# Evicting a block of queries or keys before, not after, the split of a later weight piece

### What does this kernel compute?

```
def stick_breaking_mixer(xn, w_qkv, w_out):
    B, S, _ = xn.shape
    q, k, v = jnp.split(xn @ w_qkv, 3, axis=-1)
...
    q, k, v = heads(q), heads(k), heads(v)
    scale = SB_DIM ** -0.5
    outs = []
    for qb in range(S // SB_BLOCK):
        kn = (qb + 1) * SB_BLOCK
        qi = q[:, :, qb * SB_BLOCK:kn]
        z = jnp.einsum('bhtd,bhsd->bhts', qi, k[:, :, :kn]).astype(jnp.float32) * scale
...
        outs.append(jnp.einsum('bhts,bhsd->bhtd', att.astype(v.dtype), v[:, :, :kn]))
    o = jnp.concatenate(outs, axis=2).transpose(0, 2, 1, 3).reshape(B, S, D_MODEL)
    return o @ w_out
```

### What was edited?

In the loop over the eight blocks VectorE splits piece `A_QKV + i + 3` behind the eviction of block i, and not piece `A_QKV + i + 4` as before. The piece that follows the last eviction is `A_QKV + 10`; before, it stood between the evictions of blocks 6 and 7. The first turn of the loop splits nothing, since `A_QKV + 3` is split ahead of the loop. No other engine's list is changed.

```
                 ins.then_inc(qk_sb, 1)
-                if i + 1 < N_QK:
-                    split_lo(A_QKV + i + 1 + SPLITS)
+                if i:
+                    split_lo(A_QKV + i + SPLITS)
```

### What does the profiler show before the change?

The page is one execution under the profiler, slowest core; times in us unless marked ns, Lnnn a source line. Parts: engine busy times, 40 slices in busy tenths (PEclk is TensorE's granted clock), DMA queues, the critical chain, the costliest instruction groups (busy, mean ns, idle before and its releaser), DMA issues.

```text
span 1231.2 us, 16270 instructions
## 1 busy us (share of the span) xinstructions
PE 1159.7 (94%) x6555; PEld 855.3 (69%) x6555; DVE 664.6 (54%) x736; ACT 559.9 (45%) x638; POOL 49.4 (4%) x93
## 2 busy tenths in 40 slices
PE   5989899999999899899998999989999989999986
PEld 5979778888879776687736848548568358386351
DVE  4865655545455332698606758128577058474053
ACT  4772454344444465477406637127356056263041
POOL 8010000000000022000000000000000000000000
PEclk9999999999999899899999999999999999999999
DMA  9632159655554421388799999999999899998993
GB/s 318 185 103 71 57 184 364 217 181 185 182 170 150 141 75 67 105 302 312 259 411 413 411 414 413 391 413 414 411 403 405 343 413 412 412 414 329 416 409 131
DMA packets 116736, 351.07 MB, mean 285 GB/s; under 512 B 8136, under 2 KB 55280, under 8 KB 116656
## 3 DMA queue, kind: packets, MB, share of 16 engines
q1 hardware_dynamic: 115552, 347.11, 74.2%
q0 software_dynamic: 1104, 2.86, 0.7%
HBM read 348.89 MB, written 1.05 MB: 284 GB/s over the span
## 4 chain that ended last, share of the span: by engine, by line
PE 83%; DMA 6%; DVE 5%; ACT 3%; POOL 2%; issue 1%; POOLq 0%; DVEq 0%; ACTq 0%; SPq 0%
PE ps L571 19%; PE ps L573 19%; PE ps L572 19%; PE ps L1664 8%; PE ps L1685 6%; DMA arena_a<-in_o_moe_w_dram 3%; DMA arena_c<-in_o_moe_w_dram 3%; PE ps L1609 2%; PE ps L1646 2%; DVE all_lo L1842 2%; PE ps L1621 1%; PE ps L1318 1%; DVE u_act L2270 1%; POOL level L689 1%; PE ps L1526 1%
## 5 line engine op out<-in xcount | busy, mean ns | idle before, releaser
L1842 DVE TENSOR_TENSOR all_lo<-arena_c,all_hi 128x1408 fp32r<-128x1408 f32 (+1 forms) x120 | 170.8, 1448 | 216.5 <-ACT all_hi L831 216.5
L831 ACT ACTIVATE all_hi<-arena_c 128x1408 fp32r<-128x1408 f32 (+1 forms) x120 | 146.4, 1246 | 245.9 <-DMA arena_c<-in_o_moe_w_dram 200.9
L1842 DVE TENSOR_TENSOR all_lo<-arena_a,all_hi 128x1408 fp32r<-128x1408 f32 (+1 forms) x96 | 138.2, 1471 | 25.4 <-ACT all_hi L831 25.0
L571 PE MATMUL ps<-all_hi,xg_hi 128*128 128x512 f32 (+1 forms) x384 | 145.5, 379 | 2.9 <-ACT u_act L1080 2.9
L831 ACT ACTIVATE all_hi<-arena_a 128x1408 fp32r<-128x1408 f32 (+1 forms) x96 | 119.2, 1262 | 58.0 <-PE ps L573 35.4
L573 PE MATMUL ps<-all_hi,xg_lo 128*128 128x512 f32 (+1 forms) x384 | 144.2, 376 | 0.0
L572 PE MATMUL ps<-all_lo,xg_hi 128*128 128x512 f32 (+1 forms) x384 | 143.0, 372 | 0.0
L571 PE MATMUL ps<-all_hi,x_hi 128*128 128x512 f32 (+1 forms) x336 | 125.6, 374 | 5.1 <-ACT xn L920 2.4
L1835 DVE TENSOR_TENSOR all_lo<-arena_a,all_hi 128x2048 fp32r<-128x2048 f32 x40 | 91.4, 2290 | 61.3 <-ACT all_hi L824 61.3
L572 PE MATMUL ps<-all_lo,x_hi 128*128 128x512 f32 (+1 forms) x336 | 122.2, 364 | 0.0
L573 PE MATMUL ps<-all_hi,x_lo 128*128 128x512 f32 (+1 forms) x336 | 122.1, 363 | 0.0
(11 more groups left out here) (367 smaller groups left out, 1777.9 us busy)
## 6 DMA issues: line engine op xcount, KB each, us to landing
arena_c<-in_o_moe_w_dram SPq DMA_DIRECT2D x136, 704.0 KB, 10.1
arena_a<-in_o_moe_w_dram SPq DMA_DIRECT2D x120, 704.0 KB, 10.1
arena_c<-in_o_moe_w_dram SPq DMA_DIRECT2D x45, 1024.0 KB, 15.4
arena_a<-in_o_moe_w_dram SPq DMA_DIRECT2D x35, 1024.0 KB, 17.0
arena_c<-in_e_ffn_w_dram SPq DMA_DIRECT2D x36, 512.0 KB, 7.1
arena_a<-in_e_ffn_w_dram SPq DMA_DIRECT2D x30, 512.0 KB, 5.0
arena_a<-in_e_w_in_dram SPq DMA_DIRECT2D x24, 512.0 KB, 8.8
arena_a<-in_o_w_qkv_dram SPq DMA_DIRECT2D x12, 512.0 KB, 4.4
```

Of the source, the lines that this page charges most:

```text
L571: pe.matmul(o, a_hi, b_hi, start=first, stop=False)
L831: act.activation(unit(all_hi, st), in_ring(WHERE[v][0] + off, st.size), ACT.Copy).then_inc(hi_done, 1)
L1842: tt(unit(all_lo, st), in_ring(WHERE[v][0] + off, st.size), unit(all_hi, st).bitcast(F32), ALU.subtract).then_inc(lo_done, 1)
```

### What were the times without the change?

| what | value |
|---|---|
| median of 3 runs | 1233.84 us (1230.28 to 1234.74) |
| profiled execution, its time | 1233.41 us |
| profiled execution, its span | 1231.2 us |
| PE busy | 1159.7 us (94%) |
| DVE busy | 664.6 us (54%) |
| ACT busy | 559.9 us (45%) |
| the chain that ended last | PE 83%, DMA 6%, DVE 5%, ACT 3% |
| DMA busy tenths, 40 slices | `9632159655554421388799999999999899998993` |
| PEclk, 40 slices | `9999999999999899899999999999999999999999` |

### Did it help?

The edit hardly moved the run time (-0.36%).

| | before | after |
|---|---|---|
| median | 1233.58 us (20 runs, 1230.28 to 1238.52) | 1229.49 us (20 runs, 1223.95 to 1231.48) |
| ratio, 95% interval | | 0.9964 [0.9952, 0.9975] |
| span of the profiled execution | 1231.2 us | 1227.1 us |

The kernel became 4.4 us faster by the ratio (0.0036 of 1233.58 us), 3.1 to 5.9 us by its interval.

The account below looks back on a forecast made before the run. TensorE was taken as the bound where the change acts; 1233.84 - 4.2 (wait) - 2.3 (clock) = 1227.3 us, put at 1228.0 because part of the clock's gain may get lost, range 1224.8 to 1232.0.

Parts of the forecast that it names:

- The main cause: Ahead of the attention's scores: two splits leave the wait for the last eviction, shrinking it by 4.2 us to about 0.8.
- The order costs nothing elsewhere: VectorE's list: room between blocks, low pieces wanted two blocks later, first softplus in time; the changed order costs nothing.
- The gain is carried to the end: After the attention: weight places come free earlier by the same amount, so the whole gain was counted to the end.
- The strongest way to a slower kernel: Experts' loads set the end and the clock falls elsewhere; three places give about 1241 us; slower by over 0.5%: 0.03.
- The clock's 2.3 us: First scores to second group: clock holds at 1.00 after about 1 us of idling, 2.3 us more.
- a clock that falls in other places: Elsewhere: earlier waits let the clock fall, 2.3 us each; part of the slower case, over 0.5% slower at 0.03.
- The full sum: Whole kernel: 1233.84 less 4.2 for the wait and 2.3 for the clock, giving 1227.3 us.

### Why was the prediction right, and where one step of it was not?

**The main cause: right.** The prediction said that VectorE's last eviction of keys stood behind the two splits of a later weight piece (ScalarE's into its high part, then VectorE's into its low part), which the attention's scores don't need, and that putting the eviction first takes 4.2 us (1.92 us of ScalarE's split and 2.29 us of VectorE's) out of TensorE's wait. In the trace after, that wait fell from 4.99 to 0.78 us, 4.21 us, and the whole kernel stands at 0.9964 [0.9952, 0.9975] of before, 4.4 us. Exchanging this one pair alone gave 0.9961 [0.9947, 0.9975]. With half of the wait put back (2.85 us) the kernel was 3.0 us slower than the changed one by the ratios. So the shortened wait is the cause of the measured gain, and its 4.2 us account for the size within the interval of 3.1 to 5.9 us. VectorE began the eviction 0.06 us before ScalarE's split where nothing stood in front of it (411.75 and 411.81 us in the kernel after), and 4.15 us after that start where its own split stood first in its list (417.44 and 413.29 us before). The Trainium skill says in "Trainium Architecture — The Big Picture", section "Inside one NeuronCore", that the engines have their own instruction streams and synchronize only through semaphores; the trace agrees, with these two starts.

**The order costs nothing elsewhere: right.** The first softplus follows the moved split at once (415.96 us in the kernel after), TensorE takes up its result at 420.14 us without a wait, and with the last pair alone exchanged the kernel took 0.9961 of before, so the earlier exchanges add nothing that can be measured.

**The gain is carried to the end: right as to the shift.** The strongest way to a slower kernel was that the experts' loads set the end. The changed kernel with 128 further matmuls ahead of the scores, 14.6 us of shift, took 1244.77 us, 15.4 us more by the ratios. So that stage swallowed nothing of it that can be measured.

**The clock's 2.3 us: mis-sized.** The step that failed is the second term of the sum, "2.3 us more", for a TensorE that keeps its clock behind the shorter wait. At its place it was right: the clock stayed at 1.00, and the stretch from the first scores to the second group went from 9.01 to 6.79 us. But it was counted as a gain of the whole kernel in full. With the long wait kept and TensorE kept at work in it, so that only the clock was saved, the stretch took 6.80 us and the kernel 1.0005 [0.9989, 1.0022] of before: the 2.3 us (0.9981) did not arrive. What stood in their place is the low time of the whole kernel, which is the time that TensorE spends at the low clock, worked out from the mean granted clock of the timed runs. It fell by 3.7 us with the change and by 1.5 us with the clock alone (both uncertain by about 2), not by the 6.7 us that the trace before has at the changed place. By the slope between runs of the kernel before, 0.32 us for each us of low time, the 3.7 us are worth some 1.2 us and the 1.5 us some 0.5. The prediction had named a clock that falls in other places, but only as a way to a slower kernel.

The full sum stands for a gain of 6.5 us, which lies outside the measured 3.1 to 5.9. The forecast of 1228.0, which took off a part of the clock's gain without a row for how much, stands for 5.8, at the edge of it: that it came out is in part luck. The wait's 4.2 us alone, and these with 1.2 us for the clock, both lie inside, so the measured time does not tell how much of the clock's term arrived.

**What stays open.** Why the low time of the kernel fell by less than was saved at the changed place is not settled. In the changed kernel's trace the clock was low for 10.3 us at the wait for the router and the gather behind it (6.7 before) and for 3.4 us in the first expert (none before), which looks as if it had moved there; but with half of the wait put back the trace shows the same 10.3 and 3.4 us behind 3.5 us of low clock at the changed place. It is no general rule either: with TensorE kept at work in the router's wait of the changed kernel, the clock stayed at 1.00 there and in the first expert, low time fell from 27.8 to 16.0 us, and the kernel took 0.9940 [0.9918, 0.9961] of before. That each kernel has a single trace of its places leaves room for chance.

### What carries over to other kernels?

Where an engine's list holds both what others wait for and work that merely runs ahead, look at the last turn of a loop: there the work that runs ahead has no slack to hide in, and one exchange is worth its full length. To size such a change, take the wait that shrinks and ask whether a shift at that place reaches the end; one kernel with a known delay tells it. Count a saved low-clock stretch as a gain only as far as the mean granted clock of the whole kernel rises over many runs, since the clock may be low elsewhere.

### What did the runs show of the hardware?

The wait in the first expert is 2.88 us long in several kernels, and the clock behind it differs. Timelines of TensorE, kernel before and then kernel after:

```profile
557.85 0.50 PE L571 MATMUL ps<-all_hi,xg_hi 128*128 128x512 f32 x1 [2.88 <-ACT u_act L1080]
```

```profile
551.25 0.80 PE L571 MATMUL ps<-all_hi,xg_hi 128*128 128x512 f32 x1 [2.88 <-ACT u_act L1080]
```

With the same wait the first matmul took 0.50 us at a clock of 1.00 (before) and 0.80 us at 0.50 (after); with the router's wait filled it was 0.50 us again. So the length of a wait by itself did not tell whether the clock falls. The two levels are the 1.2 and 2.4 GHz of the Trainium skill, "TensorE: Matmul & The Clock Gate", section "Part 1: The HAM clock gate (the "warmup" mystery)", which also calls the number of slow matmuls at a kernel's start "run-variable". Here the mean granted clock over a whole execution varied as well, from 0.983 to 0.994 in the 20 runs of the changed kernel.
